# Six slots for the first layer's conditioning pieces, and unread matmuls in TensorE's waits

### Which function is being tuned?

```python
def adaln(cond, w, b):
    m = jax.nn.silu(cond) @ w + b
    return m.reshape(cond.shape[0], N_MOD, D_MODEL)
...
hp = rmsnorm(xp, norm_mix[i]) * (1.0 + mp[:, 1]) + mp[:, 0]
op, st = rglru_mixer(hp, h0, *p)      # matmuls, gates, scans
xp = xp + mp[:, 2] * op
hp = rmsnorm(xp, norm_ffn[i]) * (1.0 + mp[:, 4]) + mp[:, 3]
xp = xp + mp[:, 5] * swiglu(hp, ffn_w_gate[i], ffn_w_up[i], ffn_w_down[i])
```

### What does the change do?

It has four parts. ringH gets six slots in place of three: the fourth slot of ringF, and two (hs0, hs1) that lie in the part of `h` that belongs to tile 1; the norm of tile 1, which writes there, now waits for their readers. `SLK`, the time that the scheduler adds to the modelled landing of the first layer's later conditioning pieces, goes from 6 to 2 us. `PRE` puts 4 to 9 matmuls of 512 columns after each piece of group 0; they write PSUM bank 6, and nothing reads what they write. `warm` goes through the finished schedule, and where TensorE's simulated idle time before a task is over 0.8 us, from 14 to 400 us, it puts in a burst of at most ten matmuls of 256 columns, into a bank that a later matmul with start=True overwrites, and a further burst after each task on the engine that ends the gap.

```diff
-SLK, URG = 6.0, 2.0
+SLK, URG = 2.0, 2.0
...
+NH, NHS = 4, 2
+WARM = 400.0
+PRE = (5, 6, 9, 9, 4, 4, 4, 6)
...
+    def warm(self, order, fn, banks, until):
+        done = {e: [t for t in order if t.eng == e and t.dsem is None] for e in ("act", "dve")}
+        pes = [t for t in order if t.eng == "pe"]
+        pos = {t: i for i, t in enumerate(pes)}
+        out, free = [], 0.0
+
+        def idle(i, at):
+            for t in pes[i:i + 40]:
+                bank = [banks[o] for o in t.outs if o in banks]
+                c = t.calls[0]
+                if len(bank) == 1 and c[0] == "matmul" and c[2].get("start") and all(x.finish <= at for x in t.held):
+                    return bank[0], list(t.held)
+            return None, None
+
+        def add(seq, at, k, bank, deps):
...
+            for _ in range(k):
+                n.last = fn(rec, bank)
+            n.calls = rec.calls
+            n.deps = deps
...
+        for r in order:
+            if r.eng == "pe":
+                gap = r.start - free
+                if gap > 0.8 and r.start < until and free > 14.0 and r.deps:
+                    bank, held = idle(pos[r], free)
+                    k = int(min(0.45 * gap, 1.2) / 0.11)
+                    if bank is not None and k > 0:
+                        add(r.seq, free, k, bank, held)
+                        at = free + 1.8
+                        d = max(r.deps, key=lambda t: t.finish)
+                        for t in done.get(d.eng, ()) if d.dsem is None else ():
+                            if t.finish >= at and t.finish < r.start - 0.8 and t.start < r.start and t is not d:
+                                k = int(min(0.8, 0.6 * (r.start - 0.3 - t.finish)) / 0.11)
+                                if k > 0:
+                                    add(r.seq, t.finish + 0.2, k, bank, held + [t])
+                                at = t.finish + 1.6
+                free = r.finish
+            out.append(r)
+        return out
...
-    ringH = Ring(P, ringF.slots[0:3])
+    HS = [("hs%d" % i, h[:, 4 * i:4 * i + 4, TT:2 * TT], Res()) for i in range(2)]
+    ringH = Ring(P, ringF.slots[0:NH] + HS[0:NHS])
...
+        if l == 0 and G == 0 and PRE and kc < 7:
+            P.group([(lambda e: e.matmul(banks[6], lhsT=wv[:, 0:128], rhs=wv[:, 512:1024], start=True, stop=True))
+                     for _ in range(PRE[kc])], rd=[wres], wr=[BANK[6]], prio=0)
...
+            if l == 0 and G == 0 and PRE:
+                tr = [t for t in P.tasks[-12:] if t.eng == "pe" and t.calls[0][0] == "transpose"]
+                P.group([(lambda e: e.matmul(banks[6], lhsT=wv[:, 0:128], rhs=wv[:, 512:1024], start=True, stop=True))
+                         for _ in range(PRE[7])], rd=[wres], wr=[BANK[6]], extra=tr, prio=0)
...
-        norm_tile(0, 0, 1, BM, extra=sq0 if LATE else ())
+        norm_tile(0, 0, 1, BM, extra=(sq0 if LATE else []) + snapshot([sl[2] for sl in HS]))
...
+        if WARM:
+            order = P.warm(order, lambda e, b: e.matmul(b[:, 0:256], lhsT=A["onesB"][:], rhs=A["condT"][:].rearrange("p a b -> p (a b)"),
+                                                        start=True, stop=True), P.banks, WARM)
```

More of the change, by code:

```diff
@@ L129 @@
     __slots__ = ("eng", "seq", "prio", "dur", "fin_lat", "func", "nbytes", "calls", "last", "deps", "users",
-                 "ndep", "ready", "slack", "start", "finish", "dsem", "tok", "know")
+                 "ndep", "ready", "slack", "outs", "held", "start", "finish", "dsem", "tok", "know")
 SETS = {"exp": ("exp", "tanh"), "gelu": ("gelu", "tanh"), "sqrt": ("sqrt",), "lnexp": ("ln", "exp")}
@@ L162, in _add @@
         t.slack = slack
+        t.outs = list(wr)
         t.eng, t.seq = eng, len(self.tasks)
@@ L174, in _add @@
                 deps.add(r.w)
+        t.held = []
         for r in wr:
             if r.w is not None:
-                deps.add(r.w)
-            deps.update(r.r)
+                t.held.append(r.w)
+            t.held.extend(r.r)
+        deps.update(t.held)
         deps.discard(t)
@@ L260, in schedule @@
         return order
+    def warm(self, order, fn, banks, until):
[11 more added lines that the diff above has]
+        def add(seq, at, k, bank, deps):
+            n = Task()
+            n.eng, n.seq, n.prio, n.dur, n.func, n.nbytes, n.dsem = "pe", seq, 9, k * 0.11, None, 0, None
+            n.slack, n.outs, n.held, n.users, n.ndep = 0.0, [], [], [], 0
+            rec = RecEng()
+            for _ in range(k):
+                n.last = fn(rec, bank)
+            n.calls = rec.calls
+            n.deps = deps
+            n.start, n.finish = at, at + n.dur
+            out.append(n)
+        for r in order:
[17 more added lines that the diff above has]
+        return out
     def emit(self, order, sems, dsems):
@@ L340, in emit_program @@
     BANK = [Res() for _ in range(8)]
+    P.banks = {BANK[i]: banks[i] for i in range(8)}
     RSTD = [Res(), Res()]
@@ L402, in desc @@
         def desc(slot):
-            if part:
-                return slot, A["d_modc"][G - 2, kc]
-            return slot, A["d_modw"][l, kc * 128:(kc + 1) * 128, G * 2048:(G + 1) * 2048]
+            src = A["d_modc"][G - 2, kc] if part else A["d_modw"][l, kc * 128:(kc + 1) * 128, G * 2048:(G + 1) * 2048]
+            return slot, src.rearrange("p (a n) -> p a n", n=512) if len(slot.shape) == 3 else src
         wv, wres = ring.load(desc, 1 << 20, prio=prio, slack=SLK if l == 0 and G > 0 else 0.0)
@@ L408, in mod_piece @@
                                               lhsT=condT[:, 2 * kc + blk // 2 if part else kc, :],
-                                              rhs=wv[:, blk * 512:(blk + 1) * 512], start=(kc == 0), stop=(kc == last)))
+                                              rhs=wv[:, blk, :] if len(wv.shape) == 3 else wv[:, blk * 512:(blk + 1) * 512],
+                                              start=(kc == 0), stop=(kc == last)))
                  for blk in range(4)], rd=[wres, CONST], wr=[BANK[7]], dur=0.6, prio=0)
+        if l == 0 and G == 0 and PRE and kc < 7:
+            P.group([(lambda e: e.matmul(banks[6], lhsT=wv[:, 0:128], rhs=wv[:, 512:1024], start=True, stop=True))
+                     for _ in range(PRE[kc])], rd=[wres], wr=[BANK[6]], prio=0)
         if l == 0 and G == 1 and kc == 0:
@@ L1165, in emit_program @@
     return youts + [A["_st"]]
-DNAMES = (["rf%d" % i for i in range(4)] + ["rm%d" % i for i in range(3)] + ["setup"] + ["xs%d" % i for i in range(4)] + ["xq%d" % i for i in range(8)] + ["wl%d" % i for i in range(10)]
+DNAMES = (["rf%d" % i for i in range(4)] + ["rm%d" % i for i in range(3)] + ["setup"] + ["xs%d" % i for i in range(4)] + ["xq%d" % i for i in range(8)] + ["wl%d" % i for i in range(10)] + ["hs0", "hs1"]
           + ["rg%d" % i for i in range(4)] + ["gw0", "gw1", "rt1", "rt2", "rt3"] + ["kx%d" % i for i in range(7)]
```

### Where does the old version spend its time?

One profiled execution on the slowest core, in us unless ns is written; L12 is line 12 of the kernel. 1 busy time (PEld: TensorE's weight loads), 2 busy tenths in 40 slices (PEclk: granted clock), 3 DMA queues, 4 the chain that ended last, 5 costly groups with the idle time before them and its releaser, 6 DMA issues.

```text
span 1551.7 us, 19180 instructions; the slowest of 8 cores (1532.4 to 1551.7 us)
## 1 busy us (share of the span) xinstructions
PE 1419.1 (91%) x6479; PEld 633.6 (41%) x6608; DVE 906.2 (58%) x1316; ACT 650.8 (42%) x866; POOL 225.2 (15%) x377
## 2 busy tenths in 40 slices
PE   2856998679999999999999999999999999999997
PEld 0312333234444344444444444444444444344444
DVE  1577567265868846537873364628856437744446
ACT  2596788357888625442113132632025013301023
POOL 6011003115431210011101100011110001111000
PEclk9968787789999999999999999999999999999999
DMA  9988157759653692554635664342342535984402
GB/s 177 172 162 133 34 94 175 112 84 146 101 82 59 111 215 44 86 82 82 111 61 86 112 108 80 71 76 48 54 73 34 91 61 85 188 149 84 72 1 109
DMA packets 48643, 151.51 MB, mean 98 GB/s; under 512 B 5410, under 2 KB 8994, under 8 KB 48036
## 3 DMA queue, kind: packets, MB, share of 16 engines
q0 software_dynamic: 43776, 133.32, 52.2%
q1 hardware_dynamic: 4772, 16.96, 3.5%
HBM read 270.94 MB, written 8.42 MB: 180 GB/s over the span
## 4 chain that ended last, share of the span: by engine, by line
PE 80%; DMA 7%; issue 4%; ACT 4%; DVE 4%; POOL 0%; DVEq 0%; ACTq 0%; POOLq 0%
PE pb L110 80%; DMA ringF<-modw 3%; DMA ringF<-ffn_u 2%; ACT h L105 1%; DMA ringF<-ffn_d 1%; ACT reg L105 1%; ACT L105 1%; DMA x_fm<-xin 1%; DVE tmpn L112 1%; DVE x_fm L112 1%; DVE FS L116 1%; DMA tff<-lru_w_out 0%; ACT FS L105 0%; DMA ringM<-lru_in 0%; DMA ringM<-lru_w_out 0%
## 5 line engine op out<-in xcount | busy, mean ns | idle before, releaser
L110 PE MATMUL pb<-h,ringF 128*128 128x512 bf16 x2566 | 592.7, 385 | 18.3 <-ACT h L105 9.4
L110 PEld LDWEIGHTS pb<-h,ringF 128*128 128x128 bf16 x2624 | 257.8, 99 | 333.3 <-issue 48.0
L112 DVE SCALAR_TENSOR_TENSOR x_fm<-pb,modT,x_fm 128x512 f32<-128x512 f32 (+1 forms) x264 | 192.7, 733 | 194.2 <-PE pb L110 189.3
L110 PE MATMUL pb<-FS,ringF 128*128 128x512 bf16 x1282 | 295.5, 385 | 7.0 <-DMA ringF<-ffn_d 2.8
L105 ACT ACTIVATE tff<-pb 128x512 f32<-128x512 f32 x176 | 104.8, 595 | 392.7 <-PE pb L110 392.4
L112 DVE SCALAR_TENSOR_TENSOR tff<-tff,pb 128x512 f32<-128x512 f32 x176 | 120.3, 684 | 168.7 <-ACT tff L105 168.7
L110 PEld LDWEIGHTS pb<-FS,ringF 128*128 128x128 bf16 x1312 | 128.9, 99 | 164.2 <-issue 23.6
L116 DVE TENSOR_TENSOR FS<-tff,pb 128x512 bf16<-128x512 f32 x176 | 120.4, 685 | 72.8 <-PE pb L110 70.2
L105 ACT ACTIVATE h<-x_fm 128x1024 bf16<-128x1024 f32 (+2 forms) x86 | 84.1, 994 | 141.7 <-DVE x_fm L112 134.0
L105 ACT ACT_TABLE_LOAD x84 | 107.8, 1283 | 81.2 <-PE pb L110 73.8
L110 PE MATMUL pb<-h,ringM 128*128 128x512 bf16 x538 | 125.6, 385 | 7.7 <-DMA ringM<-lru_in 3.9
(11 more groups left out here) (142 smaller groups left out, 1175.8 us busy)
## 6 DMA issues: line engine op xcount, KB each, us to landing
ringF<-ffn_g POOLq DMA_DIRECT2D x45, 512.0 KB, 5.8
ringF<-ffn_u POOLq DMA_DIRECT2D x45, 512.0 KB, 7.0
ringF<-modw POOLq DMA_DIRECT2D x36, 512.0 KB, 8.3
ringF<-ffn_d POOLq DMA_DIRECT2D x36, 512.0 KB, 7.0
x_fm<-xin SPq DMA_DIRECT2D x4, 2048.0 KB, 12.2
yout<-x_fm SPq DMA_DIRECT2D x12, 512.0 KB, 10.2
ringM<-lru_in POOLq DMA_DIRECT2D x20, 256.0 KB, 5.4
ringM<-lru_w_out POOLq DMA_DIRECT2D x19, 256.0 KB, 4.9
```

The source lines that it names most:

```text
L110: "matmul": lambda e, a, k: e.matmul(*a, **k),
L112: "scalar_tensor_tensor": lambda e, a, k: e.scalar_tensor_tensor(*a, **k),
```

### What were the times without the change?

| | us |
|---|---|
| Time before, median of 3 runs (1542.4 to 1546.83) | 1543.08 |
| The profiled execution's own time | 1553.29 |
| Span of the profiled execution, slowest core | 1551.7 |
| TensorE busy (91% of the span) | 1419.1 |
| VectorE busy (58%) | 906.2 |
| ScalarE busy (42%) | 650.8 |
| GpSimd busy (15%) | 225.2 |
| Mean granted TensorE clock, slowest core | 0.954 |
| Part of the chain that ended last that is TensorE's | 80% |

### What happened to the run time?

The edit saved 0.69% of the run time.

| | us | ratio to before, 95% interval |
|---|---|---|
| before | 1542.74 | |
| with the change | 1532.95 | 0.9931 [0.9917, 0.9945] |

The kernel became 9.8 us faster (medians of six runs each). The profiled execution took 1532.15 us.

What follows compares the result with a forecast made beforehand. The first quarter was taken as bound in turn by ScalarE's chain, TensorE and its clock, and conditioning-weight waits. Clock 9 less 2 us, slots 3 us and first group 1 us gave 11 us less: 1532 us, range 1517 to 1548.

Steps and rivals of the forecast that it cites:

- The forecast's sum: First quarter: clock 9 us less 2 us, six slots 3 us, first conditioning group 1 us; together 11 us less.
- the granted clock of 0.81 from 180 to 240 us: Between 180 and 240 us TensorE leads, its clock a mix of 1.2 and 2.4 GHz, 38% at the lower.
- The 11 us worked out from it: Between 180 and 240 us, 227 matmuls would take 49 us at full clock; 11 us are lost to the clock.
- The term: Over 160 to 320 us, bursts take back 9 us from the clock, less 2 us for bursts where no wait is.
- from 75 to 121 us TensorE's clock was to buy nothing: From 75 to 121 us the chain is mostly ScalarE's, so a higher TensorE clock gains nothing there.
- The six slots: First twelve conditioning pieces arrive earlier; about 10 us of waits outside the long one, much beside ScalarE's chain: 3 us gained.
- The long wait for a conditioning piece: One 8.5 us wait, ended at 279 us by a feed-forward ring piece; that ring gets no slot, so it stays.
- The matmuls beside the first conditioning group: Beside the first conditioning group, unread matmuls keep TensorE's clock up and give 1 us.
- The way to a slower time: 180 to 240 us lacks the planned gaps; bursts are pure work, clock stays 0.81: about 1552 us; slower 0.20.

### Why was the prediction right, and which of its steps failed?

The time came out as forecast: about 1532 us was predicted, 1532.95 us measured. Two causes make it. The larger is that the unread matmuls in TensorE's waits keep its clock high: without them the kernel took 1539.6 us, and with the same number of them cut to 16 columns 1538.41 us, at the clock of the kernel without them (0.79 from 80 to 160 us on core 1, against 0.94). The smaller is another order of work from the six slots and the shorter slack together: 1540.11 us alone, where the kernel before took 1544.18 us. The forecast's sum was near, but several of its terms were not; that they add up to the measured gain is in part luck.

- The step that failed first: the granted clock of 0.81 from 180 to 240 us was read as a mix of 1.2 and 2.4 GHz, 38% of the time at the lower one, which bursts would lift. It was no mix. In the execution that was profiled, each stretch of 5 us from 185 to 210 us read 0.81 on core 4 and 1.00 on core 1, which did the same work without any burst. From 160 to 260 us cores 0 and 1 had 0.98 and 0.97, the other six 0.79 or 0.80. That loss belonged to this execution and some others, not to the kernel: it took 1553.29 us where the median was 1543.08 us. The 11 us worked out from it are not what the bursts won back. The Trainium skill, in "TensorE: Matmul & The Clock Gate", section "Seeing it yourself", tells of a third state beside the two, a current limit at 13/16 (81.2%) of the full rate, and says that it takes a whole die. The level agrees with the 0.81 here; the whole die does not, for cores 0 and 1 stayed at 0.98 and 0.97 while cores 2 and 3 of the same die had 0.80 and 0.79.
- Where the clock really paid: with the same order of work, the kernel without bursts falls behind by 3.2 us between 119 and 157 us and by 2.9 us between 272 and 308 us, and not between 160 and 240 us. In the second of these places TensorE comes out of a wait of 9.1 us at 1.2 GHz with the chain behind it: on core 1, 48 matmuls of the feed-forward part after a norm took 0.274 us each, and 0.219 us with bursts, at a clock of 0.86 and 0.95 from 272 to 308 us. In the first the clock is 0.83 without bursts and 0.94 with them. The term was 7 us net of the cost of the bursts; measured were 1539.6 - 1532.95 = 6.7 us (5.8 us by the mean of the eight cores' spans), nearly the same size from other places.
- Right: from 75 to 121 us TensorE's clock was to buy nothing, since ScalarE leads. The kernel without bursts is 1.1 us behind at 81 us and still 1.1 us at 119 us, while the clock between is 0.68 without and 0.93 with bursts on core 1.
- The six slots: 3 us were forecast because pieces would arrive earlier, and 4.1 us were measured for slots and slack together. The size was near, the reason was not shown to hold. The slots alone have the last step of the third conditioning group 11 us earlier on core 1 and take 1545.72 us, 2.3 us more than the kernel before beside them; the slack alone takes 1548.14 us. So early pieces are not enough by themselves. What is left is the order that the scheduler makes of the same tasks, by elimination and not by a run; it may need both early pieces and a plan that counts on them. Which step of that order wins was not found: on core 1 its lead of 5.6 us at 246 us is gone at 264 us.
- The long wait for a conditioning piece was to stay as it was. It grew, from 9.8 to 13.5 us on core 1. There the piece is not late by its ring alone, it shares the DMA engines with two loads of 2 MB: with the change but no bursts it was issued 5.6 us earlier behind loads that had moved by 0.7 us, and the matmul that waits for it started at 264.31 us in place of 264.23 us.
- The matmuls beside the first conditioning group were put at 1 us and gave 0.5 us, which can't be told from nothing (1540.11 and 1539.6 us).
- The way to a slower time needed bursts as pure work at a clock that stays at 0.81. The undisturbed core's clock in that stretch was 1.00 already, and the price of the bursts there was not seen: from 157 to 244 us the kernel without bursts keeps its distance behind the changed one (4.3 and 4.7 us).

The terms as the runs give them are 4.1 us for slots and slack, 0.5 us beside the first group and 6.7 us for the bursts, 11.3 us together; measured as a whole were 9.8 us, in another session, where the kernel before was itself 1.4 us faster. The means of the eight cores' spans, without the executions at the third clock level, give 4.7 us (1534.8 to 1530.1), nothing, and 5.8 us (1530.2 to 1524.4). By the intervals of the ratios alone the kernel without bursts (0.9944 [0.9911, 0.9977]) is not told from the whole change (0.9931 [0.9917, 0.9945]); what tells them apart are the medians, these means, the run with 16 columns and the two traces laid over each other.

### What carries over to other kernels?

Where TensorE waits for a norm or an activation and the chain goes on through its next matmuls, unread matmuls of real width in the wait can save the start at half rate; columns count, not instructions. Before a clock is read as a mean of two levels, cut the stretch finer and look at the other cores of the same execution, and hold the profiled execution's own time against the median. In a kernel ordered by a list scheduler, a changed duration or slot changes the order of everything behind it, so try such constants in pairs and judge them by the time alone.

### What did the runs show of the hardware that was not expected?

TensorE's clock had a third, steady reading, 0.81, on six of eight cores at once for part of one execution. It did not take a whole die: from 160 to 260 us cores 0 and 1 stood at 0.98 and 0.97, cores 2 and 3 of the same die at 0.80 and 0.79. In the changed kernel cores 0 and 1 read 0.81 for under 5 us from 239 us on, while cores 2 and 3 read 1.00. And it did not come where the load lasted longest: from 400 to 1200 us all eight cores were busy with matmuls for some 98% of the time, in both kernels, at a granted clock of 0.99 to 1.00. In one session, 12 of 34 executions of kernels without the matmuls beside the first conditioning group had one to four cores at a mean of about 0.95, as under this reading, and none of 22 of kernels with them; whether those matmuls keep it away was not tested by itself.

A 512 KB piece issued 5.6 us earlier behind two loads of 2 MB landed no earlier on core 1: 18.3 us from issue to landing in place of 12.6 us. On core 0 it was 15.7 us in place of 14.0 us to the matmul that waits for it, so how much of an earlier issue is lost differs from core to core.
